# An encoder block on eight cores: x and the packed tables on ScalarE's DMA queue, the weights first on SyncE's

**Profile.** The page is one execution under the profiler, slowest core; times in us unless marked ns, Lnnn a source line. Parts: engine busy times, 40 slices in busy tenths (PEclk is TensorE's granted clock), DMA queues, the critical chain, the costliest instruction groups (busy, mean ns, idle before and its releaser), DMA issues.

```text
span 249.2 us, 3065 instructions; the slowest of 8 cores (247.4 to 249.2 us)
## 1 busy us (share of the span) xinstructions
PE 154.6 (62%) x1178; PEld 89.9 (36%) x1178; DVE 144.3 (58%) x339; ACT 49.0 (20%) x99; POOL 67.9 (27%) x78
## 2 busy tenths in 40 slices
PE   5779999589876997899876250653333333333351
PEld 2258976477655773676443020000000000000010
DVE  0486568794978265523317988865454444435474
ACT  2242250503214032340122003100000000000030
POOL 1488430803308000000002730462333333320000
PEclk9999999979997796899999775555555555555555
DMA  6999999999999999999999999999999999999950
GB/s 176 304 315 330 345 342 333 341 345 337 354 337 339 358 334 335 350 339 344 329 349 337 337 350 316 337 355 338 337 354 330 342 330 335 313 313 346 312 199 21
DMA packets 9104, 79.98 MB, mean 321 GB/s; under 512 B 1017, under 2 KB 1145, under 8 KB 1922
## 3 DMA queue, kind: packets, MB, share of 16 engines
q1 hardware_dynamic: 4176, 46.19, 55.0%
q0 software_dynamic: 4896, 33.56, 39.9%
q10 hardware_dynamic: 18, 0.04, 0.1%
HBM read 79.65 MB, written 0.13 MB: 320 GB/s over the span
## 4 chain that ended last, share of the span: by engine, by line
DMA 31%; PE 28%; DVE 27%; issue 6%; ACT 6%; POOL 1%; POOLq 0%; SPq 0%; DVEq 0%; ACTq 0%
DMA experts<-peer_uv,ids 18%; DMA experts<-peer_uv,late_ids 9%; PE PS L844 7%; PE PS L900 5%; DVE acc L532 4%; DMA packed<-pack 3%; DVE experts L742 3%; PE PS L830 3%; DVE win_lo L538 2%; PE PS L766 2%; PE PS L822 2%; DVE hT_lo L582 2%; PE PS L1034 2%; PE PS L1000 1%; PE PS L963 1%
## 5 line engine op out<-in xcount | busy, mean ns | idle before, releaser
L1034 PE MATMUL PS<-experts,wsel 128*32 128x256 f32 x256 | 34.6, 634 | 61.8 <-DVE wsel L745 60.0
L742 DVE CUSTOM_DVE_ANT_0 experts<-experts,PS 128x1024 f32<-128x1024 f32 x32 | 39.0, 1220 | 30.6 <-DMA experts<-peer_uv,ids 30.5
L362 POOL DMA_INDIRECT experts<-peer_uv,ids x30 | 28.6, 955 | 102.2 <-DVE ids L713 53.4
L1034 PEld LDWEIGHTS PS<-experts,wsel 128*32 128x32 f32 x256 | 6.5, 140 | 89.6 <-DVE wsel L745 87.1
L350 POOL TENSOR_TENSOR win_lo<-slot,win_hi 128x1024 fp32r<-128x1024 f32 x8 | 20.1, 2515 | 34.6 <-ACT win_hi L410 34.5
L844 PE MATMUL PS<-win_hi,hT_hi 128*128 128x512 f32 x48 | 22.7, 474 | 6.7 <-DVE win_lo L538 6.0
L900 PE MATMUL PS<-slot,csilr 128*32 128x256 f32 x256 | 19.7, 463 | 6.3 <-DMA slot<-wmid 6.3
L482 ACT ACTIVATE act_w<-dots 128x1 f32<-128x1 f32 x32 | 6.5, 203 | 80.3 <-DVE dots L742 80.3
L532 DVE SCALAR_TENSOR_TENSOR acc<-slot,csil,acc 128x512 f32<-128x512 f32 x28 | 21.1, 752 | 1.0
L844 PE MATMUL PS<-win_lo,hT_hi 128*128 128x512 f32 x48 | 21.3, 443 | 0.0
L844 PE MATMUL PS<-win_hi,hT_lo 128*128 128x512 f32 x48 | 21.0, 438 | 0.0
(11 more groups left out here) (194 smaller groups left out, 201.8 us busy)
## 6 DMA issues: line engine op xcount, KB each, us to landing
slot<-wmid SPq DMA_DIRECT2D x11, 2048.0 KB, 21.9
slot<-win SPq DMA_DIRECT2D x8, 1280.0 KB, 35.8
slot<-ada SPq DMA_DIRECT2D x4, 2048.0 KB, 32.2
slot<-wmid SPq DMA_DIRECT2D x2, 1024.0 KB, 18.5
hn<-x SPq DMA_DIRECT2D x1, 1024.0 KB, 6.9
skT<-skt SPq DMA_DIRECT2D x1, 512.0 KB, 20.4
experts<-peer_uv,ids POOLq DMA_INDIRECT x30, 24.0
packed<-pack SPq DMA_DIRECT2D x1, 436.0 KB, 8.2
```

The source lines that it names most:

```text
L362: pool.indirect_dma_start(expert(n), None, peer_uv, bass.IndirectOffsetOnAxis(ap=ids[:, n:n + 1], axis=0))\
L742: dve.tensor_tensor_reduce(out=u, in0=u, in1=PS[:, 2048:3072], scale=1.0, scalar=0.0, op0=ALU.mult, op1=ALU.add, accum_out=dots[:, n:n + 1 ...
L1034: last = mm(quad(2, 0, j), wsel3[:, n, :], expert_v(n)[:, QC * j:QC * j + QC], start=n == 0, stop=n == GATHERS - 1)
```

**Starting point.**

- median of 3 runs: 251.48 us (250.66 to 251.81)
- the profiled execution: 250.98 us, span 249.2 us on the slowest core
- bytes moved: 79.98 MB, mean 321 GB/s
- SyncE's queue (q1): 4176 packets, 46.19 MB
- gathers' queue (q0): 4896 packets, 33.56 MB
- ScalarE's queue (q10): 18 packets, 0.04 MB
- issue to landing: x (1024 KB) 6.9 us; the packed tables (436 KB) 8.2 us
- chain that ended last: DMA 31%, PE 28%, DVE 27%, issue 6%, ACT 6%

**Reference program.**

```python
h = _normalize(x) * (1.0 + scale1) + shift1          # LayerNorm, conditioned
proj = h @ w_in[i] + b_in[i]                         # fourier 256 | q 768 | k 768 | v 768
q, k = _rope(q, positions), _rope(k, positions)
mix_a = _fourier_mixer(f_in, w_fourier[i])
mix_b = _dilated_attention(q, k, v)
mix = jnp.concatenate([mix_a, mix_b], axis=-1) @ w_out[i] + b_out[i]
x = _layer_norm(DEEPNORM_ALPHA * x + (1.0 + gate1) * mix, ln1_gain[i], ln1_bias[i])
h = _normalize(x) * (1.0 + scale2) + shift2
ffn = _peer(h, ...)      # product keys: 8 heads x 16 experts for each token, rows of peer_u, peer_v
x = _layer_norm(DEEPNORM_ALPHA * x + (1.0 + gate2) * ffn, ln2_gain[i], ln2_bias[i])
```

**Modification.** The loads of x (`hn`) and of the packed tables (`packed`) are issued by ScalarE instead of SyncE, in the reverse order and ahead of its three small loads. SyncE's queue begins with the first piece of weights.

```diff
         @block.sync
         def _(sp):
-            sp.dma_start(hn[:, :], x[:, 0:2 * D]).then_inc(in_x, 16)
-            sp.dma_start(packed[:, :], pack).then_inc(in_pack, 16)
 
             for n in (*range(16), PEERQ, PEERQ + 1, GATE2, GATE2 + 1):
...
         @block.scalar
         def _(act):
+
+            act.dma_start(packed[:, :], pack).then_inc(in_pack, 16)
+            act.dma_start(hn[:, :], x[:, 0:2 * D]).then_inc(in_x, 16)
             act.dma_start(bias_row[0:1, :], in_bias).then_inc(in_bias_row, 16)
             act.dma_start(rows4[0:4, :], rows).then_inc(in_rows, 16)
             act.dma_start(row_open[0:4, :], open_rows).then_inc(in_open, 16)
```

**Estimate beforehand.** Bound by transfers at 300 to 350 GB/s and a compute chain of waits; a 13 us delay less 4 absorbed gives +9, or +3.5 with equal shares. Put between, nearer the first: 258.5 us, range 252.5 to 263.5.

**After the run.** The kernel now needs 4.7% more time.

| | before | after |
|---|---|---|
| median | 251.12 us (6 runs, 250.6 to 251.81) | 262.8 us (6 runs, 262.02 to 265.02) |
| ratio | | 1.0473 (95% interval 1.044 to 1.0506) |
| span of the slowest core | 249.2 us | 261.9 us |
| mean transfer rate over the span | 321 GB/s | 305 GB/s |
| issue to landing: packed tables / x | 8.2 / 6.9 us | 12.6 / 19.6 us |

The kernel is 11.7 us slower.

A forecast was written before the change was run, and what follows sets the result against it.

The forecast's parts named there:

- That the end would follow the start: Chain of waits from the packed tables' landing at 9.4 us to about 160 us: an opening delay reaches the indices in full.
- packets alternating: Opening transfers: the two queues' packets take turns, x lands near 17 us, the chain is delayed 13 us, +9 us in all.
- equal bytes: Opening transfers: the two queues share bytes equally, x lands near 11 us, the delay is 7.5 us, +3.5 us in all.
- 11 + 5.5 + 3.8 + 2.2 less 15.35: Opening: x's landing, bias products, row products and 2.2 us more until transposes resume, less their earlier resumption; given as 7.5 us.
- 26 packets of the gathers' queue against 125: Late in the kernel before: packets a second queue got on joining a busy one, cited for how queues share.
- The delay of the chain: Opening: bias row waits behind x, so transposes resume at 28.5 us against 15.35, 13 us late.
- What the backlog absorbs: At the first gather, 133.88 us: weights keep transfers busy to about 140, less 2 us for landing, so 4 us are absorbed.
- The strongest other side: Opening: ScalarE's queue keeps nearly full service, slack absorbs 4 to 5 us of bias delay, 251.0 us; faster had chance 0.07.

**Why the prediction was right, and where its sizes were off.**

**Main cause.** Moving x and the tables to the second queue let the weights' packets alternate with them one for one, so x landed 19.6 us after its issue instead of 6.9 and the bias row behind it 19.8 us after its issue; TensorE began at 21.63 instead of 2.70 us, and the kernel took 262.8 us against 251.12. The run that shows it is the one in which only the first 2 MB of weights were cut into packets of 4 KB instead of 16: same queues, order and bytes, 253.83 us. The same cut in the kernel before left it at 251.33 beside 250.74. With the weights held until x had landed it was 254.6, and with all loads on one queue in the new order 251.59.

**That the end would follow the start: right in the main.** The prediction read from the chain of waits that a delay at the opening reaches the expert indices in full. On the slowest core it did: the transposes ended 16.3 us later (34.44 against 18.17) and the first gather came 16.2 us later. As means of the eight cores it was 15.6 us at the transposes and 13.0 at the gathers, so part was made up on the way; where, no run shows.

**How the queues share: right in kind, wrongly hedged.** The prediction had two cases, packets alternating (x near 17 us, +9 us) or equal bytes (x near 11, +3.5; its own terms 11 + 5.5 + 3.8 + 2.2 less 15.35 give a delay of 7.15 and not 7.5, so +3.15), and put its time between them, nearer the first. Equal bytes fell: from 10 to 12 us the two queues had 36 and 37 packets but 0.44 and 0.12 MB. From 12 to 14 us they had 44 and 44 packets. The Trainium skill, "DMA: Bandwidth & Descriptors", section "Queues, rings and completion order", says that each transfer engine round-robins between its queue rows packet by packet. The trace agrees, if its rows are taken for those packets.

The doubt came from a misread line, 26 packets of the gathers' queue against 125 of SyncE's from 134 to 140 us in the kernel before. Cut in two (134 to 137, then 137 to 140), that window shows that the gathers' queue had no packet at all in its first half:

```profile
q1 hardware_dynamic: 74, 1.06, 100.6%
...
q1 hardware_dynamic: 51, 0.77, 70.3%
q0 software_dynamic: 26, 0.21, 21.6%
```

So 26 against 125 says nothing about how two busy queues share.

**When x lands: mis-sized.** 17 us was forecast, 20.95 measured. The forecast let 4.8 MB pass at 335 GB/s, 14 us from 3 us on. The trace shows 5.3 MB from 3 us until x was used (2.73 to 13.3 us, 2.57 after that), which at 335 GB/s is 1.5 us more. The other 2.2 us lie in the rate up to 13.3 us, 265 GB/s. Why it was low is open: from 6 to 12 us it was 241 GB/s against 292 before, but from 4 to 6 us the same alternation of 16 KB and 3.4 KB packets moved 325 GB/s.

**The delay of the chain: mis-sized with it.** The forecast let the transposes resume at 28.5 us, 13 us late. In the trace they resumed behind the row copy at 31.61, 16.3 us late. The bias row landed 4.6 us later than forecast (21.63 for 17); the row products (3.4 us for 3.8) and the copy of their result (1.1 for 2.2) were shorter.

**What the backlog absorbs: right in kind, a little less than forecast.** The forecast was 4 us, from 46 MB of weights against the first gather. Each profiled execution gives a pair, the delay of the first gather and the growth of the span, here as means of its eight cores against those of the kernel before:

| change | first gather later | span longer | absorbed |
|---|---|---|---|
| x and tables on ScalarE's queue | 13.0 us | 9.65 us | 3.35 |
| the same, small loads ahead of them | 13.7 | 10.8 | 2.9 |
| the same, first weights in 4 KB packets | 5.25 | 1.9 | 3.4 |
| kernel before, only the small loads late | 16.9 | 13.3 | 3.6 |
| x and tables alone first, weights held | 3.9 | 3.15 | 0.8 |
| all five loads on SyncE's queue | 1.4 | 0.2 | 1.2 |

Four runs lie between 2.9 and 3.6 us. In the fifth, 0.93 MB of transfers (2.7 us) had also been taken out of the opening, so the backlog was smaller. In the sixth the delay was shorter than the backlog, and nearly all of it was absorbed.

**The time forecast: near by its range, not by its point.** 258.5 us was forecast and 262.8 measured, near the upper end of 252.5 to 263.5. By packets alternating alone the forecast's terms give +9 us; measured were +11.7, for the later landing of x and for the smaller backlog. The hedge toward equal bytes took off another 1.5.

**The strongest other side: did not occur.** It needed ScalarE's queue to keep nearly full service. x took 19.6 us instead of 6.9 from issue to landing. Its other half, that a delay of about 4 us costs next to nothing, was borne out by the run with all five loads on one queue: bias products 5.7 us late, 0.85 us lost.

**Which of the two late loads.** The prediction put the whole delay on the bias row behind x. That is the chain of the kernel after, but not a cause by itself. With the small loads put back ahead and the bias row at 3.14 us the kernel still took 262.31, since x then was used only at 24.39; with x on time and the bias row at 23.50 it took 265.4. A bias row on time with x at 21 us was not run. An estimate from the two traces (9.0 us from the first use of x to the end of the transposes with the bias row on time, 13.5 with it behind x) gives the bias row about 4.5 of the 16.3 us.

**What to carry to other kernels.**

Here a second queue added no bandwidth to a full one (321 GB/s before, 305 after); it was served packet for packet, so a load of rows of 3.4 and 8 KB beside one of 16 and 10 KB waited for the long ones. What the first instructions need belongs at the head of the one queue that carries the bulk (0.85 us lost in the new order there), or beside bulk whose packets are as short as its own (2.4 us lost with 4 KB packets). A small load that the first engine waits for belongs ahead of everything big: 37 KB behind the first 4.7 MB of weights cost 14 us. Before a delay is priced, ask what hides it: here transfers were the bottleneck and the first 3 to 3.6 us of a delay of the gathers cost nothing, while every microsecond beyond cost about one. The Trainium skill, "DMA: Bandwidth & Descriptors", section "Rules for kernel authors", says that spreading loads over the issuing engines buys no bandwidth, only issue time. The runs agree, with 0.9 us of earlier weight issue gained and 11.7 us lost.

**What was not expected of the hardware.**

With the small loads put ahead, the tables were issued 1.2 us later (1.98 instead of 0.79 us), and x was used 3.4 us later. ScalarE's queue moved its first rows of the tables about 3 us later (between 6 and 7 us instead of between 3 and 4), and until then SyncE's queue had the engines nearly alone: from 4 to 6 us 41 of its packets of 16 KB went through and none of ScalarE's queue. So the queue that issues second can lose more than the difference of the issues; why it began so late is not shown.

The 4 KB bias row, issued behind x on the same queue, was used at 8.39 us and x at 8.92 on the slowest core of the run with all loads on SyncE, and before x on six of its eight cores; a load behind another on one queue need not land behind it.
